# Eight turns of an attention layer: a loop of three rounds of two turns, or all eight written out

## The chip, the cores and the metric

One Trainium2 chip, one core of it. The time is device microseconds of one execution of the whole kernel; the number given for a kernel is the median of its runs. The kernel is written directly to the five engines: TensorE (matmuls and transposes), VectorE, ScalarE, GpSimd, and SyncE, whose queue issues transfers. Each engine has its own list of instructions and meets the others only through semaphores.

## What is computed

Three layers over a sequence of 1024 rows of width 1024, in float32: a retention layer with four heads, a layer of windowed attention with sixteen heads, and a layer with two branches of causal attention. The change lies in the third. Cut to what matters:

```python
h = rms_norm(x, g_pre, eps)
qa, ka, va, fa, za, qb, kb, vb, zb, gates = split(h @ w_in)
log_f = log_sigmoid(fa + b_forget)
# branch "fox": 8 heads of 64, softmax(q k^T / 8 + c_t - c_s), c = cumsum(log_f), causal
ya = fox_attention(qa, ka, va, log_f) * silu(za)
# branch "diff": 4 heads, two score matrices each, rope on q and k
yb = rms_norm((softmax(q1 k1^T) - lam * softmax(q2 k2^T)) @ vb, g_subln) * 0.8 * silu(zb)
merged = sigmoid(gate_a) * (ya @ w_branch[0]) + sigmoid(gate_b) * (yb @ w_branch[1])
out = x + rms_norm(merged @ w_out, g_post)
```

## The kernel before, in words

`build` runs the layers one behind the other: `retention_layer`, `window_layer`, `branches_layer`. Products in full precision are made from a high and a low part of each operand (`products`, L82 to L92): three matmuls of 128x512 for each of eight blocks of the inner dimension, so 24 a tile of 128 rows.

`branches_layer` calls `attend` (both attention branches) and `merge` (gates, output product). In `attend` the heads are worked off in eight **turns**: fox pair 0, diff head 0, fox pair 1, diff head 1, and so on to diff head 3 (`PAIRS` is 4). A fox turn does two heads of 64, a diff turn one head with two score matrices. A turn goes through eight **tiles** t of 128 query rows. In tile step t TensorE does the scores of tile t of this turn (`scores`, L1934), transposes the probabilities of tile t - 1 and multiplies them by the values (`transpose_probs`, `values`), and, put in between in pieces, projects tile t of the *following* turn (`project`, L1864), whose q and k are transposed too (`transpose_qk`). At t = 0 "tile t - 1" is the last tile of the turn before, so turns overlap by a step or two.

Each engine has its own function for one turn: `turn_sync` (L1800), `turn_pool` (L1839), `turn_pe` (L1933), `turn_act` (L2092), `turn_dve` (L2251). SyncE loads the weights of a coming turn (L1772), the row of decay sums of a fox turn (L1776) and stores finished columns (L1808). ScalarE copies projections and q, k out of PSUM (`copy_projection` L2019 to L2026, `copy_qk` L2040), splits weights into high parts and takes the exponentials; VectorE adds decay and mask to the scores while it takes the row maximum (`logits`, L2326 to L2342), splits off the low parts, and scales; GpSimd adds the mask to the diagonal blocks (L1845) and takes inverse roots (L1851).

`in_turns` (L1616) hands the turns to such a function. Before, it calls the body for the first turn (fox 0) as plain text, opens a loop on the engine of `PAIRS - 1` = 3 rounds with the text of two turns in it (diff i, then fox i + 1), and calls the body for the last turn (diff 3) as plain text again. All five engines have this loop, each its own, and none waits for another at its end. A `Turn` (L1579) carries whether it is fox, a register or none, and a fixed offset; `number` (L1594) makes a semaphore count or a row of DRAM from it, a plain integer where there is no register and a sum with the register otherwise:

```python
def number(self, per, plus):
    return self.ahead * per + plus if self.reg is None else self.reg * per + (self.ahead * per + plus)
```

`at_least` (L157) leaves a wait out where the count is an integer of 0 or less. The retention layer has a loop of its own over the four heads (L338 on TensorE, L437 on ScalarE, L560 on VectorE); the window layer and `merge` are written out.

Of the kernel before, what the change touches and what calls it, by code (L numbers as in the profile page):

```python
# [53 lines left out]
PAIRS = 4  # L54
# [1560 lines left out]

def in_turns(eng, body):  # L1616

    body(Turn(True, None, 0), None, Turn(False, None, 0))
    with eng.Fori(0, PAIRS - 1) as i:
        body(Turn(False, i, 0), Turn(True, i, 0), Turn(True, i, 1))  # L1620
        body(Turn(True, i, 1), Turn(False, i, 0), Turn(False, i, 1))
    body(Turn(False, None, PAIRS - 1), Turn(True, None, PAIRS - 1), None)

def attend(nc, x, ident, dram, hT, w_raw, w_at, rstd, qkT_fox, gates_0, yT_dram, y_raw, w_br_raw, ahead_in):
# [16 lines left out]
    with ExitStack() as ctx:  # L1642
# [126 lines left out]
        def _(sp):  # L1769
# [30 lines left out]
            def turn_sync(turn, prev, following):  # L1800
                for t in range(steps(following)):
# [19 lines left out]
                    if t == 2 and not turn.fox and following:  # L1821
# [3 lines left out]
                        load_c(following)  # L1825

            in_turns(sp, turn_sync)
            for n in range(2):
                sp.wait_ge(y_out[n], 16 * PAIRS * TILES)

        @block.gpsimd
        def _(pool):
            pool.memset(minus_half[:], -0.5).then_inc(consts_set, 1)
            pool.memset(ones, 1.0).then_inc(consts_set, 1)
            pool.memset(zero[:], 0.0).then_inc(consts_set, 1)
            pool.wait_ge(consts_set, 3)
            pool.wait_ge(const_in, 144)

            def turn_pool(turn, prev, following):  # L1839
                def diagonal(t):  # L1840

                    if t == 0:
                        pool.wait_ge(c_in, turn.number(16, 16))
                    at_least(pool, logits_done, turn.tiles(t - 1))
                    pool.tensor_tensor(c_diag[:, t % 2], c_row[:, :, t * P:(t + 1) * P],  # L1845
                                       causal[:].rearrange("p (a n) -> p a n", a=1).broadcast_to([P, 2, P]), ALU.add).then_inc(cd_done, 1)

                def inverse_root(turn, t):
                    pool.wait_ge(oms_done, turn.number(TILES, t + 1))
                    at_least(pool, orstd_done, turn.number(TILES, t))  # L1850
                    pool.tensor_tensor(o_pow[:], o_ms[:], minus_half[:], ALU.pow).then_inc(opow_done, 1)  # L1851

                for t in range(steps(following)):
                    if turn.fox and t < TILES:
                        diagonal(t)
                    last = ago(turn, prev, t, 1)
                    if last and not last[0].fox:
                        inverse_root(*last)

            in_turns(pool, turn_pool)  # L1860

        @block.tensor
        def _(pe):
# [69 lines left out]
            def turn_pe(turn, prev, following):  # L1933
# [56 lines left out]
                for t in range(steps(following)):  # L1990
# [19 lines left out]
                    if t < TILES:  # L2010
                        project(following or GATES, t, range(7, KT))

            in_turns(pe, turn_pe)

        @block.scalar
# [860 lines left out]
```

## Time and profile before

| what | us |
| --- | --- |
| median of three runs | 2452.34 |
| the three runs | 2446.66, 2452.34, 2452.53 |
| the profiled execution | 2451.77 |
| its span, first to last instruction | 2449.7 |
| TensorE busy in it | 2296.2 |
| scores of the eight turns begin at | 1461.64, 1541.79, 1618.12, 1699.13, 1777.41, 1858.86, 1935.20, 2014.44 |

Times in the profile count from the first instruction. The loop runs from 1541.79 us (diff 0) to 2014.44 us (diff 3 begins): it goes round at 1699.13 and 1858.86 us. PE is TensorE's matmuls, PEld its weight loads, DVE VectorE, ACT ScalarE, POOL GpSimd, SP SyncE; a q behind an engine's name (PEldq, ACTq) is an instruction that its sequencer handles alone, such as a branch. "PEclk" is the granted clock of TensorE as a share of 2.4 GHz; 0.50 is 1.2 GHz.

### The profile page before, as it was taken

Reading aid. Unit: us, or ns where it says so; the run is one execution under the profiler, and the core shown is the slowest. Engines: PE = TensorE matmul, PEld = TensorE weight load, DVE = VectorE, ACT = ScalarE, POOL = GpSimd, SP = SyncE. Lnnn points to the kernel's source line nnn. Section 1 sums busy time; section 2 is a strip of 40 time slices with the busy share of each in tenths; the row PEclk is TensorE's granted clock in tenths of the full one; section 3 lists DMA queues with packets and bytes.
Section 4 is the critical chain, followed back from the end, with each engine's and each line's share of the span. In section 5 each row is a group of like instructions: output and inputs, shape, how many; then the busy total and the mean of one; then the engine's idle time right before and its main releaser. Section 6 shows DMA issues by size and latency. Waiting matters only on the chain. (4 is left out here: it accounts for less than half of the span.)

```text
span 2449.7 us, 33964 instructions
## 1 busy us (share of the span) xinstructions
PE 2296.2 (94%) x11898; PEld 1836.2 (75%) x11898; DVE 1115.6 (46%) x3122; ACT 886.0 (36%) x2276; POOL 202.7 (8%) x315
## 2 busy tenths in 40 slices
PE   6999999999979997999989799999999999799998
PEld 5888888888858877677767687767767676688876
DVE  4355264352552114445543335665665665533342
ACT  4142241340442113545542233544444444423232
POOL 1000000000000000122110000010010100101013
PEclk9999999999989999999999899999999999899999
DMA  4111111111144213011134401111011102334322
GB/s 140 37 52 52 67 46 62 43 60 36 49 165 164 78 64 117 9 50 50 50 115 133 163 9 50 59 42 43 25 43 59 43 12 72 113 89 120 96 95 86
DMA packets 125298, 175.10 MB, mean 71 GB/s; under 512 B 7576, under 2 KB 73176, under 8 KB 123616
## 3 DMA queue, kind: packets, MB, share of 16 engines
q1 hardware_dynamic: 119088, 157.39, 19.7%
q10 hardware_dynamic: 6064, 15.84, 1.7%
q8 instruction: 82, 1.34, 0.2%
q14 instruction: 64, 0.52, 0.1%
HBM read 143.79 MB, written 29.42 MB: 71 GB/s over the span
## 5 line engine op out<-in xcount | busy, mean ns | idle before, releaser
L91 PE MATMUL heads_p_ps<-ret_w_second_hi_sb,ret_hT_hi_sb 128*128 128x512 f32 x384 | 150.7, 392 | 0.8 <-DVE ret_w_second_lo_sb L515 0.8
L91 PE MATMUL heads_p_ps<-ret_w_second_lo_sb,ret_hT_hi_sb 128*128 128x512 f32 x384 | 149.7, 390 | 0.0
L91 PE MATMUL heads_p_ps<-ret_w_second_hi_sb,ret_hT_lo_sb 128*128 128x512 f32 x384 | 149.4, 389 | 0.0
L91 PE MATMUL att_proj_ps<-br_w_second_hi_sb,br_hT_hi_sb 128*128 128x512 f32 x272 | 117.4, 431 | 2.6 <-DVE br_w_second_lo_sb L2169 2.6
L91 PE MATMUL att_proj_ps<-br_w_second_lo_sb,br_hT_hi_sb 128*128 128x512 f32 x272 | 106.9, 393 | 0.0
L91 PE MATMUL att_proj_ps<-br_w_second_hi_sb,br_hT_lo_sb 128*128 128x512 f32 x272 | 106.7, 392 | 0.0
L2129 ACT ACTIVATE br_x_sb<-br_x_sb,att_max_neg_sb 128x256 f32<-128x256 f32 (+7 forms) x128 | 97.8, 767 | 14.0 <-DVE att_max_neg_sb L2342 13.7
L2608 ACT ACTIVATE mrg_yT_hi_sb<-br_y_raw_sb 128x1024 fp32r<-128x1024 f32 x32 | 33.9, 1060 | 142.3 <-PE mrg_b_ps L2539 119.7
L91 PEld LDWEIGHTS heads_p_ps<-ret_w_second_hi_sb,ret_hT_hi_sb 128*128 128x128 f32 x384 | 72.0, 188 | 17.3 <-issue 2.4
L91 PEld LDWEIGHTS heads_p_ps<-ret_w_second_lo_sb,ret_hT_hi_sb 128*128 128x128 f32 x384 | 72.1, 188 | 15.6
L91 PEld LDWEIGHTS heads_p_ps<-ret_w_second_hi_sb,ret_hT_lo_sb 128*128 128x128 f32 x384 | 72.1, 188 | 15.2
L2539 PE MATMUL mrg_b_ps<-mrg_w_br_hi_sb,mrg_yT_hi_sb 128*128 128x256 f32 x256 | 74.3, 290 | 9.2 <-DVE mrg_w_br_lo_sb L2700 8.4
L91 PE MATMUL swa_p_ps<-swa_w_first_hi_sb,swa_hT_hi_sb 128*128 128x512 f32 x160 | 70.5, 441 | 10.5 <-DVE swa_qn_sb L1425 7.0
L91 PE MATMUL att_proj_ps<-br_w_fox_hi_sb,br_hT_hi_sb 128*128 128x512 f32 x144 | 65.4, 454 | 13.2 <-ACT att_vz_fox_sb L2026 7.8
L1959 PEld LDWEIGHTS att_t_ps<-all_ident_sb,br_x_sb 128*128 128x128 f32 x432 | 47.5, 141 | 35.8 <-issue 24.7
L414 ACT ACTIVATE ret_w_second_hi_sb<-early_w_kv_sb 128x512 fp32r<-128x512 f32 x52 | 28.5, 622 | 126.2 <-PE heads_p_ps L91 126.2
L2539 PE MATMUL mrg_b_ps<-mrg_w_br_lo_sb,mrg_yT_hi_sb 128*128 128x256 f32 x256 | 73.4, 287 | 0.0
L2539 PE MATMUL mrg_b_ps<-mrg_w_br_hi_sb,mrg_yT_lo_sb 128*128 128x256 f32 x256 | 73.4, 287 | 0.0
L2722 DVE TENSOR_TENSOR mrg_sig_sb<-mrg_b_ps,mrg_sig_sb 128x512 f32<-128x512 f32 x32 | 22.0, 689 | 112.5 <-PE mrg_b_ps L2539 112.3
L841 DVE TENSOR_TENSOR early_x_rows_sb<-ret_out_y_ps,early_x_rows_sb 128x512 f32<-128x512 f32 x16 | 10.9, 688 | 133.8 <-PE ret_out_y_ps L768 133.8
L319 POOL TENSOR_TENSOR heads_o_rstd_sb<-heads_o_ms_sb,heads_minus_half_sb 128x1 f32<-128x1 f32 x32 | 17.6, 550 | 645.9 <-ACT heads_o_ms_sb L503 645.9
L1959 PE MATMUL att_t_ps<-all_ident_sb,br_x_sb 128*128 128x128 f32 x432 | 68.2, 282 | 2.4 <-DVE br_x_sb L2274 1.3
(471 smaller groups left out, 6508.6 us busy)
## 6 DMA issues: line engine op xcount, KB each, us to landing
early_w_kv_sb<-a_w_blocks SPq DMA_DIRECT2D x28, 1024.0 KB, 5.4
all_w_block_sb<-w_turns SPq DMA_DIRECT2D x12, 2048.0 KB, 9.2
br_y_raw_sb<-branch_yT_dram SPq DMA_DIRECT2D x32, 512.0 KB, 4.2
ret_o_dram<-early_x_rows_sb ACTq DMA_DIRECT2D x32, 256.0 KB, 2.4
all_w_block_sb<-swa_turns SPq DMA_DIRECT2D x4, 2048.0 KB, 9.5
ret_out_o_rows_sb<-ret_o_dram ACTq DMA_DIRECT2D x6, 1024.0 KB, 5.2
x_dram<-early_x_rows_sb SPq DMA_DIRECT2D x12, 512.0 KB, 3.1
heads_v_sb<-x SPq DMA_DIRECT2D x8, 512.0 KB, 4.3
```

Of the source, the lines that this page charges most:

```text
L91: mm = pe.matmul(out, rows[a], w[b], start=(k == 0 and a + b == 0), stop=(k == KT - 1 and b == 1))
L319: pool.tensor_tensor(o_rstd[:, t % 2:t % 2 + 1], o_ms[:, t % 2:t % 2 + 1], minus_half[:], ALU.pow).then_inc(orstd_done, 1)
L414: act.activation(w_at(kind)(k)[0], w_raw[:, k % HALF, :], ACT.Copy).then_inc(w_hi, 1)
L841: dve.tensor_tensor(x_rows[:, t % 2, cols], p_y[t % 2][half][:], x_rows[:, t % 2, cols], ALU.add).then_inc(x_added, 1)
L1959: tr = pe.transpose(p_tr[b][:, j * P:(j + 1) * P], probs[:, t % 2, a, (lo + j) * P:(lo + j + 1) * P], ident[:])
L2129: act.activation(part, part, ACT.Exp, bias=max_neg[:, t % 2, a:a + 1], scale=SCALE, accum_out=p_sum[:, t % 2, a:a + 1]).then_inc(exp_done, 1)
L2539: mm = pe.matmul(p_br[b][:, n * QW:(n + 1) * QW], rows[i], w[j], start=(k + i + j == 0), stop=(k == PAIRS - 1 and j == 1))
L2608: act.activation(y_parts[t % 2][0][:], y_raw[:, t % RAWS], ACT.Copy).then_inc(y_hi, 1)
L2722: dve.tensor_tensor(sig[:, t % 2, :], p_br[t % 2][:], sig[:, t % 2, :], ALU.mult).then_inc(prod_done, 1)
```

## The change

`in_turns` calls the body eight times with plain integers in place of the loop. Every turn is then text of its own on each of the five engines; counts and DRAM rows are integers. The turns, their order, and what is done in each stay as they are.

```diff
 def in_turns(eng, body):
 
-    body(Turn(True, None, 0), None, Turn(False, None, 0))
-    with eng.Fori(0, PAIRS - 1) as i:
-        body(Turn(False, i, 0), Turn(True, i, 0), Turn(True, i, 1))
-        body(Turn(True, i, 1), Turn(False, i, 0), Turn(False, i, 1))
-    body(Turn(False, None, PAIRS - 1), Turn(True, None, PAIRS - 1), None)
+    turns = [None] + [Turn(fox, None, pair) for pair in range(PAIRS) for fox in (True, False)] + [None]
+    for prev, turn, following in zip(turns, turns[1:], turns[2:]):
+        body(turn, prev, following)
```

## Rows read from the trace of the kernel before

**Rows 1.** The page's first part: busy us, share of the span, instructions.

```profile
PE 2296.2 (94%) x11898; PEld 1836.2 (75%) x11898; DVE 1115.6 (46%) x3122; ACT 886.0 (36%) x2276; POOL 202.7 (8%) x315
```

**Rows 2.** Waits of TensorE, 1455 to 2110 us: total us, times, longest.

```profile
PE att_proj_ps L91 <- ACT att_vz_fox_sb L2026: 15.4, 10, 3.8
...
PE att_s_ps L1941 <- issue: 3.8, 2, 2.1
```

**Rows 3.** Whole turns (window, us, busy by engine, clock, DMA): second, third diff turn.

```profile
1699.10:1777.40 78.30, 75.33 (x395) 56.33 (x395) 47.60 (x196) 38.04 (x118) 4.19 (x6) 0.96 0.14 48
...
1858.90:1935.20 76.30, 73.67 (x395) 55.21 (x395) 47.52 (x196) 38.08 (x118) 4.18 (x6) 0.98 0.15 49
```

**Rows 4.** Same view: last steps of fox turns 1 to 4, first steps of diff turns.

```profile
1529.96:1541.79 11.83, 11.50 (x78) 8.25 (x78) 8.78 (x30) 6.51 (x15) 0.00 (x0) 1.00 0.03 8
1541.79:1552.19 10.40, 10.40 (x80) 8.30 (x80) 7.15 (x23) 5.34 (x15) 0.00 (x0) 1.00 0.47 146
1685.57:1699.13 13.56, 11.57 (x79) 8.26 (x78) 8.78 (x30) 6.51 (x15) 0.00 (x0) 1.00 0.05 13
1699.13:1711.39 12.26, 11.96 (x80) 9.44 (x81) 7.22 (x23) 5.33 (x15) 0.00 (x0) 0.86 0.51 164
1844.85:1858.86 14.01, 11.58 (x79) 8.26 (x78) 8.78 (x30) 6.51 (x15) 0.00 (x0) 1.00 0.05 13
1858.86:1869.27 10.41, 10.41 (x80) 8.32 (x81) 7.16 (x23) 5.34 (x15) 0.00 (x0) 1.00 0.44 146
2002.61:2014.44 11.83, 11.50 (x78) 8.24 (x77) 8.78 (x30) 6.51 (x15) 0.00 (x0) 1.00 0.03 7
```

**Rows 5.** Timeline of TensorE: start, us, instruction, idle time before it.

```profile
1699.13 0.49 PE L1941 MATMUL att_s_ps<-att_qkT_diff_sb 64*128 64x128 f32 x4 [1.66 <-issue]
...
1767.87 0.50 PE L91 MATMUL att_proj_ps<-br_w_fox_hi_sb,br_hT_hi_sb 128*128 128x512 f32 x1 [2.39 <-ACT att_vz_fox_sb L2026]
...
1858.86 0.49 PE L1941 MATMUL att_s_ps<-att_qkT_diff_sb 64*128 64x128 f32 x4 [2.11 <-issue]
...
2014.44 0.49 PE L1941 MATMUL att_s_ps<-att_qkT_diff_sb 64*128 64x128 f32 x4
```

**Rows 6.** Line 1619, the loop: ns min/median/max, first and last start.

```profile
L1619 POOLq COMPARE_BRANCH  x3: 40/50/55, 1668.7 to 1985.7; - x3
...
L1619 PEldq COMPARE_BRANCH  x3: 79/3332/3786, 1695.5 to 2012.5; - x3
...
L1619 DVEq COMPARE_BRANCH  x3: 60/68/72, 1696.6 to 2013.7; - x3
...
L1619 ACTq COMPARE_BRANCH  x3: 40/45/50, 1696.9 to 2013.9; - x3
```

**Rows 7.** Timeline of ScalarE: first activation of the first and second diff turn.

```profile
1541.98 0.38 ACT L2021 ACTIVATE att_qk_sb<-att_proj_ps 128x256 f32<-128x256 f32 x1 [0.40 <-PE att_proj_ps L91]
...
1700.05 0.38 ACT L2021 ACTIVATE att_qk_sb<-att_proj_ps 128x256 f32<-128x256 f32 x1 [2.86 <-issue]
```

**Rows 8.** Columns as rows 3: stretches with TensorE's clock at the low level.

```profile
1700.70:1704.10 3.40, 3.16 (x8) 2.51 (x9) 3.03 (x7) 2.76 (x7) 0.00 (x0) 0.50 0.00 0
...
1769.00:1772.30 3.30, 3.30 (x10) 2.41 (x9) 3.30 (x15) 0.00 (x0) 0.00 (x0) 0.50 0.00 0
...
2079.60:2086.40 6.80, 5.73 (x15) 4.48 (x16) 5.80 (x21) 1.70 (x5) 0.00 (x0) 0.50 0.00 0
```

**Rows 9.** Columns as rows 3: third to seventh step, first and second fox turn.

```profile
1482.97:1529.96 46.99, 46.76 (x288) 34.01 (x287) 27.14 (x115) 18.97 (x53) 2.94 (x4) 1.00 0.03 8
1638.52:1685.57 47.05, 46.88 (x289) 33.98 (x288) 27.22 (x115) 18.98 (x53) 2.94 (x4) 1.00 0.03 8
```

**Rows 10.** Line 338, the retention layer's loop on TensorE; columns as rows 6.

```profile
L338 PEldq COMPARE_BRANCH  x4: 76/218/244, 207.8 to 701.2; - x4
```

**Rows 11.** Columns as rows 3: one round of retention's loop, one of the third layer's.

```profile
212.10:376.50 164.40, 163.87 (x749) 134.84 (x749) 73.16 (x148) 50.56 (x111) 4.40 (x8) 1.00 0.15 52
1696.90:1856.20 159.30, 151.33 (x854) 111.62 (x853) 96.61 (x392) 73.06 (x221) 11.35 (x16) 0.98 0.13 41
```

## The prediction

> **What bounds the kernel now.** I read the page's first part, then the waits, then the third layer turn by turn and tile step by tile step. TensorE is busy 94% of the span [rows 1], so time can come only from its idle stretches or from stretches in which its clock is low. Among its waits in the third layer [rows 2] the largest is on ScalarE's copies of the projection, 15.4 us in 10 waits; the change touches none of these copies nor their order. The third largest, 3.8 us in two waits, is put down to "issue": TensorE waited for nothing that the profile shows.
>
> Whole turns tell where those two lie. The second diff turn takes 78.30 us and the third 76.30 [rows 3], for the same work. Single tile steps place the difference [rows 4]. The last step of a fox turn takes 11.83 us in the first turn (on the way into the loop) and 11.83 in the fourth fox turn (on the way out), but 13.56 and 14.01 in the two fox turns after which the loop goes round. The first step of a diff turn takes 10.40 and 10.41 us, but 12.26 after the first time round. Everything else repeats. On TensorE's own timeline the first scores after each time round start after 1.66 and 2.11 us of idle time, "issue" both times; the scores after the loop's end have none [rows 5].
>
> The instruction that stands there is the loop's compare and branch, line 1619 [rows 6]. On TensorE it runs three times: 3786 ns at most, 3332 as the median, 79 at least. It is taken twice, so the two long ones are the taken ones and the short one is the exit. Some of the 3.3 to 3.8 us is covered, since matmuls already handed over still run; 1.66 and 2.11 us are left as idle time. VectorE's and ScalarE's branches last 40 to 72 ns as instructions, but the first activation after them starts 2.86 us late for "issue", against 0.40 us behind TensorE at the loop's entry [rows 7]. So all three engines stop for about the same time, each for its own branch.
>
> **The change, part by part.** *Removed: two taken branches on each of five engines.* TensorE's share is read from rows 4. Last steps: 13.56 - 11.83 = 1.73 and 14.01 - 11.83 = 2.18, in sum 3.91 us. First steps: 12.26 - 10.40 = 1.86 us after the first time round and 10.41 - 10.40 = 0.01 after the second, so 1.87. The 1.86 us is a matter of the clock: in the 3.4 us behind the first idle stretch the granted clock is 0.50, the 1.2 GHz level, with 8 matmuls recorded [rows 8]; behind the second one the step shows 1.00 and no loss [rows 4]. Sum: 3.91 + 1.87 = 5.78 us. ScalarE's and VectorE's stops lie beside TensorE's; if TensorE's alone went, they would hold its next step almost as long, but they go together. GpSimd is through its branch, 50 ns, at 1668.7 us the first time [rows 6], 30 us ahead of the turn change at 1699.13 [rows 5], so its branch is worth nothing; SyncE's queue holds transfers alone, dealt with next.
>
> *Removed: register arithmetic for counts and addresses.* In the loop every wait that depends on the round needs an instruction of its own ahead of it. What these are worth shows in the third to seventh step of a fox turn: 46.99 us written out, 47.05 in the loop [rows 9], in both with the clock at 1.00. That is 0.06 us a turn; for six looped turns at most 0.4 us. I take 0, since in steps where TensorE is 46.88 of 47.05 us busy the arithmetic runs ahead, hidden behind matmuls. SyncE's stores of finished columns and loads of weights lose their address arithmetic too; their cover is a tile step or more (five of them take 47 us in rows 9), and a store or a load that goes 0.1 us earlier finds nobody waiting. Only with that cover gone would it be worth 0.1 us a transfer.
>
> *Added: code.* Four turns of text (first, two in the loop, last) become eight. No instruction, order, buffer or wait of the computation moves, no wait is added, and no engine's queue gets anything new ahead of another instruction. What the trace cannot show is whether text read once stops the engines more often than text in a loop. From below: nothing, as in the first turn and at the loop's exit, where text is also read for the first time and the steps are the shortest of their kind [rows 4, 9]. From above: a stop like a taken branch at each of the six turn changes that the loop covers, 6 x 2.2 = 13 us. I take nothing, because the written-out turn is the nearest row: the same instructions, first read, without a stop.
>
> *Weighed against a rule.* In the retention layer the loop's branch on TensorE lasts 218 ns as the median, 244 at most [rows 10], a fifteenth of 3332; one round there holds 749 matmuls and 148 VectorE instructions, against 854 and 392 here [rows 11]. So a taken branch is not dear in itself, it is dear in this loop. The Trainium skill, Advanced Engine Details and Errata, section Control Flow Timing, puts a compare and branch at about 108 ns; by it the two branches would be worth 0.2 us and the sum would be 2451.6 us. Rows 6 are against it here: 3332 and 3786 ns.
>
> *Where the stall goes.* With the branch away, the first scores wait for what they wait for at the exit: nothing [rows 5]. Next late in the turn is the idle time that each of the three looped diff turns has in its last step (2.39 us ahead of the matmul at 1767.87, rows 5), part of rows 2's 15.4; it comes from the order of ScalarE's work and stays.
>
> **Sum.** The profiled execution took 2451.77 us (span 2449.7, 2.07 around it). 2451.77 - 5.78 = 2445.99, say 2446.0. Against the median of the runs shown, 2452.34, which is 0.57 above the profiled one, that is 0.26% less. The runs shown lie between 2446.66 and 2452.53, so one execution differs from the next by as much as this change is worth. About 0.3%, 7.4 us, is what a measurement of this kernel can tell from no change; my sum is 1.4 us short of it.
>
> **The rivals.**
> *More low clock goes than the one stretch.* Behind the first time round three more stretches of these turns have the low level, one of them behind the 2.39 us of rows 5; the first and the last stand in rows 8 (10 matmuls in 3.3 us, 15 in 6.8). The idle stretch of 2.11 us had no such stretch behind it, the shorter one of 1.66 us had: whether one follows is not told by the idle time alone. With 3.8 us less ahead, each of these can go or come, for 1.86 us apiece [rows 4]. If one or two go besides: 2446.0 - 1.9 = 2444.1, or 2442.3. For it: the kernel before reached 2446.66 in one run, so about 5.7 us of such luck exists. Against: as many could come.
>
> *The branch is not what holds the engines.* If the idle time belonged to something that comes with the work of a round, for instance transfers of weights at the turn's start, the text written out would keep it, and only arithmetic would go: 2451.4 to 2451.8. The same would come if the compiler kept a loop. For it: the profile names no releaser, and the page's rule above. Against: the same work at entry and exit has no such gap [rows 4, 5]. A partial form, in which the clock falls somewhere else in exchange, gives 2446.0 + 1.9 to 3.8, up to 2449.8.
>
> *Slower: the written-out text stops TensorE at the turn changes.* Place: the start of a turn, when all three engines go on to text of some 850 matmul and weight-load instructions that they have not read yet. Price: a stop as in rows 5, about 2 us, with 1.86 us of low clock behind some of them. The gain of 5.8 us is eaten by three such stops; with one at each of six turn changes it is 2446.0 + 13 = 2459. It decides from the third. For it: no long written-out run of these turns is in the trace. Against: the first turn and the turn behind the exit show none. The Trainium skill, Runtime: NRT & Kernel Launch, section Instruction fetch mechanics, speaks against it too: text read in order is fetched ahead, and crossing a block is mostly hidden.
>
> **How the numbers follow.** Forecast as summed, 2444.6 to 2448, 0.51. More low clock gone, 2442 to 2444.6: 0.38. Gap stays or the clock gives it back, 2448 to 2452: 0.06. Slower, from 2453 on, about 2459: 0.05. Faster by over 0.3% (below 2445.0) is the second case: 0.38. Within 0.3% are the first and third: 0.57. Slower: 0.05. The range takes in the first two cases, one low stretch more below and the exchange of the clock above: 2441 to 2449.5.
>
> **What would show it.** Right: no branch instruction of line 1619 in the trace; last steps of all fox turns but the final one at 11.8 us, first steps of all diff turns at 10.4; no "issue" among TensorE's waits in the third layer; third to seventh steps unchanged at 47.0 us; the layers ahead of the third one unchanged. Wrong: idle time on TensorE at turn starts with no releaser (text is waited for), or the 3.9 us of idle time gone and the span not, which would put the answer in the granted clock.

## The result and the profile after

The written-out kernel takes 2439.09 us (median of six runs, 2436.09 to 2440.33), the kernel before 2450.40 beside it (six runs, 2446.66 to 2454.11). The ratio is 0.9953, 95% interval 0.994 to 0.9966: 11.3 us less. The forecast was 2446.0 with a lower end of 2441.0: the sign is the forecast's, the size nearly twice its 5.8, and the time is below the range.

The profiled execution after took 2439.62 us, and its page begins:

```profile
span 2437.8 us, 33063 instructions
...
PE 2289.1 (94%) x11898; PEld 1833.1 (75%) x11898; DVE 1115.6 (46%) x3122; ACT 886.0 (36%) x2276; POOL 201.8 (8%) x315
```

The counts of matmuls, VectorE and ScalarE instructions are those of [rows 1]; 901 instructions are gone (33964 before), none of them of a kind that this line counts. TensorE's waits between 1453 and 2100 us:

```profile
PE att_proj_ps L91 <- ACT att_vz_fox_sb L2024: 14.7, 10, 3.8
...
PE att_o_ps L1986 <- DVE att_y_sb L2313: 6.0, 2, 3.4
...
PE att_t_ps L1957 <- DVE br_x_sb L2355: 3.1, 3, 1.3
```

"issue" is no longer among TensorE's waits [rows 2]; the wait for ScalarE's copies stays. The steps of the forecast, in the view of [rows 4], with the third to seventh step of the second fox turn between them:

```profile
1682.77:1694.60 11.83, 11.48 (x79) 8.25 (x78) 8.78 (x30) 6.50 (x15) 0.00 (x0) 1.00 0.02 6
1694.60:1704.85 10.25, 10.25 (x81) 8.31 (x80) 7.11 (x23) 5.33 (x15) 0.00 (x0) 1.00 0.54 170
1837.57:1849.40 11.83, 11.48 (x79) 8.25 (x78) 8.78 (x30) 6.50 (x15) 0.00 (x0) 1.00 0.02 7
1849.40:1859.65 10.25, 10.25 (x81) 8.31 (x80) 7.11 (x23) 5.33 (x15) 0.00 (x0) 1.00 0.50 166
1635.76:1682.77 47.01, 46.77 (x288) 34.01 (x288) 27.15 (x115) 18.99 (x53) 2.94 (x4) 1.00 0.03 8
```

The last fox steps are the 11.83 that was forecast, the losses by stop and by low clock are gone, and the fox steps 3 to 7 stay at 47.0 [rows 9]. But the first diff steps are 10.25, not 10.40 [rows 4]: something small is gone that was not in the sum.

**Where it went.** Three stretches of the span: ahead of the turns, the eight turns (first scores to the last step), and all behind them. First the kernel before, then the one after, with the columns of [rows 3]:

```profile
1461.64:2075.12 613.48, 585.90 (x3315) 432.27 (x3314) 372.97 (x1522) 281.62 (x838) 43.39 (x61) 0.98 0.14 46
2075.12:2449.72 374.60, 341.65 (x1873) 294.97 (x1872) 137.95 (x181) 119.03 (x228) 59.77 (x60) 0.96 0.32 98
1541.79:2014.44 472.65, 450.63 (x2557) 332.66 (x2556) 289.70 (x1176) 219.20 (x660) 34.04 (x48) 0.99 0.13 41
```

```profile
1459.64:2065.29 605.65, 579.52 (x3315) 428.90 (x3314) 372.44 (x1522) 281.25 (x838) 43.39 (x61) 0.99 0.14 46
1539.66:2004.60 464.94, 445.69 (x2558) 330.34 (x2557) 288.81 (x1176) 218.82 (x660) 34.08 (x48) 0.99 0.13 42
2065.29:2437.84 372.55, 340.98 (x1873) 295.12 (x1872) 138.17 (x181) 119.01 (x228) 58.86 (x60) 0.96 0.32 98
```

The last stretch begins where the last turn's last step begins. The turns up to there lost 613.48 - 605.65 = 7.83 us, of it 472.65 - 464.94 = 7.71 between the start of diff 0 and of diff 3, where the loop was (called the loop stretch below). In the last stretch (called the part behind the turns), where the change touched no instruction, 374.60 - 372.55 = 2.05 us went. Ahead, 1461.64 - 1459.64 = 2.00 us; the executions below show that this part is scatter. So there are three questions: is the forecast's 5.78 in the 7.7, what is the rest of the 7.7, and what are the 2 us in the part behind the turns.

### The profile page after: what moved, and what is told of

Read it like the earlier page. It is cut to its first block and busy times, and to the rows that moved or that the text cites. A ratio compares the mean times of both kernels' runs of the same rounds, so it can differ in the third digit from the quotient of the medians.

```text
span 2437.8 us, 33063 instructions
## 1 busy us (share of the span) xinstructions
PE 2289.1 (94%) x11898; PEld 1833.1 (75%) x11898; DVE 1115.6 (46%) x3122; ACT 886.0 (36%) x2276; POOL 201.8 (8%) x315
```

## The experiments

A theory of each run is told with what was expected of it. Beside medians, the loop stretch and the part behind the turns are read from each profiled execution, since the scatter of a whole execution (5 to 8 us between lowest and highest) is as large as what is looked for.

### One round instead of three: the arithmetic alone

```diff
-    with eng.Fori(0, PAIRS - 1) as i:
-        body(Turn(False, i, 0), ...)
+    with eng.Fori(0, 1) as i:
+        for n in range(PAIRS - 1):
+            body(Turn(False, i, n), Turn(True, i, n), Turn(True, i, n + 1))
+            body(Turn(True, i, n + 1), Turn(False, i, n), Turn(False, i, n + 1))
```

> The six looped turns written out, but inside a loop of a single round, so that every count and DRAM row still comes from a register (value 0) while no branch is ever taken. Theory A (taken branches and what the clock does behind them are the gain; register arithmetic is worth 0.6 us a diff turn, read from the changed kernel's steps, so 1.8 us, plus nothing in fox turns): about 2441 us, diff steps as long as before (first step 10.40, fourth 8.33, fifth 8.87), last steps of fox turns 11.83. Theory B (register arithmetic carries the half of the gain that the forecast lacked): 2444 to 2446 us. If it is 2450, the branches were nothing.

2440.24 us (five runs), ratio 0.9951, 0.9938 to 0.9965; loop stretch 464.80. It says nothing of the arithmetic: the program has 33078 instructions, 15 more than the written-out one, so a register that holds one value only was turned into plain integers. It is another execution of the kernel after.

### Whose stop is it: TensorE's loop alone, the other four alone

```diff
-def in_turns(eng, body):
+def in_turns(eng, body, looped=False):
+    if looped:
+        ...
+    ...
-            in_turns(pe, turn_pe)
+            in_turns(pe, turn_pe, looped=True)
```

The second kernel has `looped=True` for SyncE, GpSimd, ScalarE and VectorE instead.

> TensorE alone keeps the loop of three rounds; the other four engines are written out. Theory A: TensorE's own two stops come back, 1.7 and 2.2 us of idle time before the first scores of the second and third diff turn, with low clock behind one of them or none: 2444 to 2446 us, last fox steps 13.5 to 14.0 twice. Rival (the stops of ScalarE and VectorE are what TensorE felt): 2439 to 2441 us, no idle time there beyond 0.5 us.

> ScalarE, VectorE, GpSimd and SyncE keep the loop; TensorE is written out. Theory A: the scores come without a stop, but the next projection waits for ScalarE's copy, which comes some 2.9 us late, so 1.5 to 2.5 us of idle time stands there twice and the time is 2442 to 2446 us, with last fox steps at 11.83 and first diff steps at 12 or more. Rival (TensorE's branch alone matters): 2439 to 2440 us.

TensorE alone in the loop: 2445.84 us (11 runs), ratio 0.9982, 0.9973 to 0.9991. The other four: 2448.61 (11 runs), 0.9992, 0.9983 to 1.0001, above the 2442 to 2446 that was expected. Together the two gains are much less than the whole one. First fox 2's last step with TensorE in the loop, then diff 1's fourth and fifth steps together:

```profile
1683.21:1696.77 13.56, 11.58 (x79) 8.25 (x78) 8.78 (x30) 8.11 (x20) 0.00 (x0) 1.00 0.05 13
...
1721.65:1738.49 16.84, 16.84 (x88) 12.70 (x87) 9.84 (x45) 8.99 (x30) 1.39 (x2) 1.00 0.12 47
```

and with the other four in it, fox 2's last step, diff 1's first step, the same two steps, and TensorE's timeline behind the turn change:

```profile
1685.07:1696.91 11.84, 11.50 (x79) 8.25 (x78) 8.78 (x30) 6.51 (x15) 0.00 (x0) 1.00 0.02 6
1696.91:1709.68 12.77, 10.71 (x80) 8.32 (x80) 7.23 (x23) 5.34 (x15) 0.00 (x0) 1.00 0.40 127
...
1724.41:1741.62 17.21, 17.18 (x89) 12.71 (x88) 9.96 (x46) 9.02 (x30) 1.40 (x2) 1.00 0.14 54
```

```profile
1700.39 0.50 PE L91 MATMUL att_proj_ps<-br_w_fox_hi_sb,br_hT_hi_sb 128*128 128x512 f32 x1 [1.97 <-ACT att_vz_diff_sb L2031]
```

With its own loop TensorE stops in the last fox step, 13.56 as before. With the others' loop it passes there (11.84) and stands 1.97 us in the next step, waiting for the copy of a ScalarE that is late. So the stops lie beside each other, and either side alone keeps most of the loss, as the forecast had said of them: over the four steps at the two turn changes (last fox step and first diff step of each) 47.79 us with TensorE in the loop and 49.11 with the others, against 50.23 before and 44.16 after. The fourth and fifth diff steps tell something else: 17.21 with the other engines in the loop (17.21 before, too), 16.84 with TensorE alone in it (16.85 after). What is lost there does not come from TensorE's instructions but from the other engines': 0.18 us of it small stops of VectorE (below), and 0.18 us that stay with the branch told ahead (below), where these small stops are absent and the same two steps take 17.03 us.

### One time round less

```diff
-    with eng.Fori(0, PAIRS - 1) as i:
+    with eng.Fori(0, PAIRS - 2) as i:
...
+    body(Turn(False, None, PAIRS - 2), Turn(True, None, PAIRS - 2), Turn(True, None, PAIRS - 1))
+    body(Turn(True, None, PAIRS - 1), Turn(False, None, PAIRS - 2), Turn(False, None, PAIRS - 1))
```

> The loop goes two rounds and the third round's two turns are written out behind it, so each engine takes one branch back in place of two. Theory A (each round costs its stop of about 2 us, low clock behind it, and the looped turns their arithmetic): half to two thirds of the way back, 2443 to 2446 us, one last fox step of 13.5 to 14.0. Rival (the loss comes with having a loop at all, not with each round): near 2450 us. Rival (only text length matters): 2439 us.

2446.36 us (11 runs), ratio 0.9981, 0.9972 to 0.999, just above the 2443 to 2446 expected: about 40% of the gain for one taken branch of two. In its execution the second turn change is clean and the third round's first step is 10.25, the plain text's. But its loop stretch is 471.20, only 1.45 below the 472.65 of before: at the change from diff 2 to fox 3 the granted clock was 0.88, and these two steps took 27.46 us, against 26.0 to 26.4 in the profiled executions of before and after. That one low stretch gave back 1.1 to 1.4 us.

### The same loop with its branch told ahead

```diff
-    with eng.Fori(0, PAIRS - 1) as i:
+    with eng.bass.Fori(0, PAIRS - 1, engines=bass.OrderedEngineSet([eng.engine]), hint_back_edge=True) as i:
```

2444.01 us (11 runs, 2439.57 to 2447.19) beside 2450.28 for the kernel before: ratio 0.9974, 0.9965 to 0.9983, or 6.3 us less; 2441 to 2443 had been expected. The loop's line, as in [rows 6], then the last fox step and first diff step at both times round, and the loop stretch:

```profile
L1619 PEldq BRANCH_PREFETCH_HINT  x3: 31/31/50, 1541.6 to 1853.3; - x3
...
L1619 PEldq COMPARE_BRANCH  x3: 80/221/249, 1697.1 to 2008.4; - x3
```

```profile
1687.22:1699.04 11.82, 11.47 (x78) 8.24 (x77) 8.78 (x30) 6.50 (x15) 0.00 (x0) 1.00 0.02 6
1699.04:1709.43 10.39, 10.39 (x81) 8.30 (x80) 7.16 (x23) 5.33 (x15) 0.00 (x0) 1.00 0.46 149
1843.08:1854.91 11.83, 11.48 (x78) 8.24 (x77) 8.78 (x30) 6.51 (x15) 0.00 (x0) 1.00 0.02 6
1854.91:1865.34 10.43, 10.43 (x81) 8.31 (x80) 7.16 (x23) 5.34 (x15) 0.00 (x0) 1.00 0.46 146
...
1543.53:2010.32 466.79, 448.42 (x2558) 331.40 (x2557) 289.86 (x1176) 219.49 (x660) 34.11 (x48) 0.99 0.12 41
```

TensorE's taken branches fall from 3332 and 3786 ns to 221 and 249, both stops and the low clock behind the first one are gone, and the loop stretch is 466.79 against 472.65: 5.9 us. The four steps alone take 44.47 us against 50.23: 5.76, and 49.90 to 50.41 in five further executions of the loop told of below. Nothing but the announcement was added, so what the taken branches of before waited for was the text at their target, which arrives in time when it is asked for ahead. The rest of the 5.9 is mixed: VectorE's small stops are gone too (0.5 us in three rounds), and the change from diff 1 to fox 2 took 26.52 us in this execution, against 26.23 before. The written-out kernel's stretch, 464.94, is another 1.85 us shorter: that is what the branch does not explain.

The announcement has a price of its own. Behind the loop's exit VectorE stands once, with nothing late, in the second step of diff 3:

```profile
2025.34 0.29 DVE L2267 SCALAR_TENSOR_TENSOR att_z_silu_sb<-att_z_e_sb,att_vz_diff_sb 128x128 f32<-128x128 f32 x1 [2.63 <-issue]
```

Neither the kernel before nor the one after has this stop. Here it cost TensorE only 0.1 us (the next step is 7.58 in place of 7.49). That text behind the loop is not at hand at the exit would fit; no run tests it.

### The third layer alone

Loop, written out, and loop told ahead once more, with the first two layers left out: x stands in place of their result and the factors of the norm are 1.

```diff
-            retention_layer(nc, ident, dram, early)
-            window_layer(nc, ident, dram, early, stats)
+        skip_two_layers(nc, ident, dram, w_block, stats)
         branches_layer(nc, ident, dram, w_block, stats, dram["out"])
```

> The third layer alone, with its loops; the first two layers are left out (rows of x in place of their result, factors of 1). Beside its written-out twin it takes away the variation of the layers ahead. It should take about 1050 us; what counts is the distance to the twin.

> The third layer alone, turns written out, first two layers left out. Theory A (stops 3.9, low clock 1.9, arithmetic 2.1, read from the two traces): 7 to 9 us less than its looped twin. Rival (the loops cost more in most executions than in the one that was profiled, since stops or the clock behind them vary): 10 to 12 us less. Rival (part of the 11 us came in the layers ahead of the change): 6 us less or under.

> The third layer alone with hinted loops, first two layers left out. The distance to the written-out twin is the price of register arithmetic by itself: theory A 1.5 to 2.5 us; the forecast's reading (arithmetic hidden) 0 to 0.4 us. The distance to the looped twin is the price of the stops and of the clock behind them: theory A 5 to 7 us.

Medians of five runs: 1094.21 (1091.47 to 1094.58) in the loop, 1087.18 (1085.17 to 1089.03) written out, 1092.67 (1088.84 to 1094.54) told ahead. Loop stretch, part behind, and (for the last two) the first seven steps of the second diff turn; loop, written out, told ahead:

```profile
184.99:657.41 472.42, 450.62 (x2557) 332.90 (x2556) 290.12 (x1176) 219.60 (x660) 33.95 (x48) 0.99 0.12 41
718.14:1089.93 371.79, 339.88 (x1873) 293.57 (x1872) 137.95 (x181) 119.20 (x228) 58.80 (x60) 0.96 0.31 99
```

```profile
340.81:402.18 61.37, 61.15 (x341) 46.41 (x340) 36.80 (x164) 30.71 (x99) 3.46 (x5) 1.00 0.17 60
185.66:651.06 465.40, 447.19 (x2557) 331.43 (x2557) 289.16 (x1176) 218.84 (x660) 33.90 (x48) 0.99 0.12 42
711.77:1083.40 371.63, 340.86 (x1873) 294.78 (x1872) 138.92 (x181) 119.08 (x228) 57.92 (x60) 0.96 0.31 99
```

```profile
345.51:407.22 61.71, 61.56 (x340) 46.39 (x339) 36.88 (x164) 30.74 (x99) 3.46 (x5) 1.00 0.17 59
190.16:656.78 466.62, 447.09 (x2558) 330.16 (x2557) 289.60 (x1176) 219.35 (x660) 33.89 (x48) 0.99 0.12 41
```

By the stretch, stops and clock are worth 472.42 - 466.62 = 5.8 us and the rest 466.62 - 465.40 = 1.2 us. The rest is seen at the clock of 1.00 in steps without a stop: 61.71 - 61.37 = 0.34 us in seven steps of one diff turn, so 1.0 in three diff turns. By the medians the shares are the other way round, 1.5 and 5.5 us. The spread of the told-ahead kernel, 5.7 us, is as large as that difference, and its profiled execution lost 3.3 us ahead of the turns (first scores at 108.75, against 105.46 and 105.81). Another 1 us of the distance lies behind its loop stretch: VectorE's stop at the exit, 2.41 us here, makes the fifth step of diff 3 9.56 us long in place of 8.62. This case takes the stretches, and its medians do not confirm them. In the part behind the turns loop and written-out text take the same in sum, 371.79 and 371.63: the 2 us of the whole kernel are not there.

### Copies, empty instructions, and 160 small ones

Copies of both kernels, to tell scatter from effect:

> The kernel before once more, for a second profiled execution. Open are some 3 to 4 us of the 11 that neither the turns of the profiled executions (7.8 us) nor the third layer alone (7.0 us) show. Theory V (the loops' price varies: the clock falls behind both stops in many executions): the turns from the first scores to the last step of the last turn take 613 to 616 us, against 605.5 to 606.0 written out. Theory E (it lies elsewhere, in low clock of the layers ahead or of the tail and merge): turns again 612.5 to 613.5, and 1461 us or more ahead of them or 374 us or more behind.

> The changed kernel once more, for a second profiled execution. Both theories: turns 605.5 to 606.0 us. Theory E: less than 1460.5 us ahead of the turns and less than 373 us behind them; theory V: the stretches ahead and behind as in the kernel before, 1461 and 374.

> The kernel before a third time. As for the second: theory V turns of 613 to 616 us, theory E turns of 612.5 to 613.5 and the rest of the distance outside them.

> The changed kernel a third time. As for the second: turns 605.5 to 606.0 us; under theory E the sum of the stretches ahead and behind is 2 to 4 us below that of the kernel before in the mean over three executions of each, under theory V it is the same within 1 us.

The copies of before took 2448.30 and 2447.41 us (11 runs each), ratios 0.9992 (0.9983 to 1.0001) and 0.9995 (0.9986 to 1.0004); those of after 2439.13 and 2440.47 (five each), 0.9957 and 0.9964. Over three executions each, the turns average 613.10 and 605.45 us. Ahead of the turns nothing differs: 1456.35 to 1461.64 against 1459.16 to 1461.74.

Then the place of the text behind the turns. The trace of before has one small thing that speaks for it: VectorE stands 0.5 us for itself, with nothing late, ahead of the product at line 2315, in the seventh step of the last turn. Its timeline before and after:

```profile
2069.26 0.35 DVE L2315 SCALAR_TENSOR_TENSOR att_y_sb<-att_o_ps,att_o_rstd_sb,att_z_silu_sb 128x128 f32<-128x128 f32 x1 [0.48 <-DVE att_o_rstd_sb L2293]
```

```profile
2059.08 0.35 DVE L2313 SCALAR_TENSOR_TENSOR att_y_sb<-att_o_ps,att_o_rstd_sb,att_z_silu_sb 128x128 f32<-128x128 f32 x1
```

First 60 or 120 empty instructions (`nop`) per engine at the start of the third layer were to shift the text:

```diff
+            for _ in range(60):
+                dve.nop()
```

> The kernel before with 60 empty instructions on each engine at the third layer's start, so that all text behind them lies 60 instructions further on. What counts is the stretch from the last turn's last step to the end: 373.6 to 375.2 us in three executions of the kernel before, 371.2 to 372.6 in four of the written-out text. Theory P (where the text behind the turns happens to lie decides): the stretch moves out of the 373.6 to 375.2, and lies elsewhere again with 120. Theory L (the loop itself leaves something behind): 373.6 to 375.2 as before. The turns, 612.6 to 613.5 us before, stay over 610 under both.

> As the one with 60, with 120 empty instructions. Theory P: a stretch behind the turns that differs by over 1 us from 374.4 in at least one of the two; theory L: 373.6 to 375.2.

> The changed kernel with 60 empty instructions on each engine at the third layer's start. Theory P: the stretch behind the turns leaves 371.2 to 372.6 us with 60 or with 120. Theory L: it stays there. The turns stay at 605.3 to 606 us unless text is late inside them.

> As the one with 60, with 120 empty instructions. Theory P: a stretch of over 372.6 us in at least one of the two; theory L: 371.2 to 372.6 us.

They left no instruction in the trace, and in the loop the stop stood at the same instruction: the text was not shifted, and they tell nothing of it. They are further executions: 374.69 and 374.25 us behind the turns in the loop, 373.71 and 372.13 written out. Then real ones, 80 small copies on VectorE and 80 on ScalarE at the same place:

```diff
+            for n in range(80):
+                act.activation(qk[:, n:n + 1], ident[:, n:n + 1], ACT.Copy)
...
+            for n in range(80):
+                dve.tensor_copy(rot[:, n:n + 1], ident[:, n:n + 1])
```

> The kernel before with 80 small copies (128x1, into columns that are written again later) on VectorE and 80 on ScalarE at the third layer's start, so that these two engines' text behind them lies 80 instructions further on. They cost some us ahead of the turns, which don't count here. Theory P (where the text behind the turns lies decides): VectorE's 0.5 us stop ahead of its scaling of the sixth output tile of the last turn is gone or stands at another instruction, and the stretch from the last turn's last step to the end leaves 373.6 to 375.2 us. Theory L (the loop leaves it behind): stop and stretch stay.

> The changed kernel with the same 80 small copies on VectorE and ScalarE. Theory P: a stop of about 0.5 us without a releaser or behind VectorE's own last instruction turns up somewhere in VectorE's written-out text, and the stretch behind the turns leaves 371.2 to 373.7 us, or the one of the looped kernel does. Theory L: 371.2 to 373.7 us. The turns stay at 605.3 to 607 us under both.

VectorE's waits on itself between 1455 and 2110 us, in the kernel before, then the shifted loop (where these two products have no such wait), then the shifted written-out text:

```profile
DVE att_o_gap_sb L2289 <- DVE att_o_high_sb L2287: 0.9, 3, 0.3
...
DVE att_y_sb L2315 <- DVE att_o_rstd_sb L2293: 0.5, 1, 0.5
```

```profile
DVE br_x_sb L2239 <- DVE br_x_sb L2236: 0.4, 1, 0.4
```

```profile
DVE att_y_sb L2317 <- DVE att_o_rstd_sb L2295: 0.5, 1, 0.5
...
DVE br_x_sb L2237 <- DVE br_x_sb L2234: 0.4, 1, 0.4
```

The 0.5 us stop went out of the loop kernel. In the written-out one a stop of that length came in, at the same line but in another turn (third step of diff 1, 1717.07 us); the 0.3 us stops of the loop, one a round, went too. So these belong to where an instruction lies in the text, not to the loop. The stops at the turn changes do not: ScalarE's text was shifted by 80 as well, and its first activations there still start 2.52 and 2.54 us late. Counting all records of VectorE's queue in the traces, 768 lie between the two stops of the shifted written-out kernel, 513 between the last two of the kernel with one time round less, and, the loop's text counted once, 639 between the first and the last of the kernel before: within one, all are multiples of 128. Such even spacing fits text that is fetched in blocks; the fetch itself is not seen.

The part behind the turns is 371.99 us in the shifted loop (373.57 to 375.19 in the five others of that text) and 373.79 in the shifted written-out kernel (371.15 to 373.71 in the six others). The second can't come from its stop, which lies far ahead of that part. The first can: from the start of the last step to the last products with the values the kernel before, the one after and the shifted loop show

```profile
2075.12:2096.44 21.32, 14.45 (x65) 10.42 (x64) 13.81 (x42) 9.00 (x25) 1.39 (x2) 0.84 0.01 3
```

```profile
2065.29:2085.27 19.98, 13.36 (x64) 9.60 (x64) 13.47 (x42) 9.01 (x25) 1.39 (x2) 0.90 0.02 5
```

```profile
2073.01:2092.95 19.94, 13.38 (x64) 9.63 (x64) 13.44 (x42) 9.01 (x25) 1.39 (x2) 0.89 0.01 4
```

## Why the prediction was right or wrong

**The 5.78 us: right, in place, cause and size.** Stops of 3.91 us and a low clock of 1.87 us were forecast for the two taken branches. With the branches told ahead the four steps at the turn changes are 5.76 us shorter and stand at 11.82, 10.39, 11.83 and 10.43; the medians differ by 6.3. The stops lie beside each other, as the forecast said: leave one side's and most of it stays.

**The register arithmetic: the step that failed first.** The forecast put it at 0, "at most 0.4 us", from the third to seventh steps of fox turns alone [rows 9]. It is about 1.5 us. The first seven steps of a diff turn take 61.71 to 61.77 us with the branch told ahead (six turns in two executions) and 61.28 to 61.37 written out: 0.4 us a turn. The second to seventh steps of a fox turn take 55.71 to 55.77 and 55.63 to 55.68 (one 55.73): 0.1 us a turn. With TensorE alone in the loop both are the written-out ones, so it is not TensorE's own arithmetic. The kernel before shows the way it takes, as diff 3 is plain text there too. First diff step, looped (scores at 1541.79), then plain (2014.44):

```profile
L160 DVEq ALU_OP  x2: 40/46/52, 1542.3 to 1542.4; - x2
...
1542.52 0.15 DVE L2326 COPY att_held_sb<-att_lam_neg_sb 128x1 f32<-128x1 f32 x1 [1.39 <-PE att_s_ps L1941]
...
1545.84 0.68 DVE L2274 COPY br_x_sb<-att_t_ps 128x512 f32<-128x512 f32 x1
...
1546.02 1.22 PE L1959 MATMUL att_t_ps<-all_ident_sb,br_x_sb 128*128 128x128 f32 x8
```

```profile
2014.98 0.15 DVE L2326 COPY att_held_sb<-att_lam_neg_sb 128x1 f32<-128x1 f32 x1 [1.10 <-PE att_s_ps L1941]
...
2018.26 0.68 DVE L2274 COPY br_x_sb<-att_t_ps 128x512 f32<-128x512 f32 x1
...
2018.67 1.03 PE L1959 MATMUL att_t_ps<-all_ident_sb,br_x_sb 128*128 128x128 f32 x8
```

In the loop VectorE has two register instructions ahead of its first work on the new scores, in diff 3 none. It begins 0.73 us behind the scores in place of 0.54, is still 0.23 us late at its copy of transposed probabilities (4.05 and 3.82), and TensorE's eight transposes, the last four of which need the bank that this copy empties, take 1.22 us in place of 1.03. The step is 10.40 in place of 10.26. For the other steps that lose time this way is argued, not followed.

The trace had a row for it:

```profile
2014.44:2024.70 10.26, 10.26 (x81) 8.32 (x80) 7.11 (x23) 5.33 (x15) 0.00 (x0) 1.00 0.50 159
```

The bound from fox turns was carried to diff turns that had their own written-out counterpart, unread. VectorE's small stops in the loop, 0.5 us in all, were at nothing in the forecast too.

**The text behind the turns: the second term at nothing, and 2.1 us shorter.** Over five executions of the loop's text and six of the written-out one, the part behind averages 374.46 and 372.35 us. No instruction there is changed. Two places hold 1.7 of the 2.1 us.
- From the start of the last step to the last products with the values: 21.22 and 20.07 us on average. VectorE's 0.5 us stop lies one step ahead; TensorE waits there for ScalarE's copy of a projection, which in turn waited for VectorE: 2.97 us, 2.63 after, and the granted clock of the stretch is 0.84 against 0.90. It goes with the stop: 20.83 to 21.33 in the six executions in which VectorE stops there, 19.94 to 20.52 in all others of the whole kernel, among them TensorE alone in the loop (19.99) and the shifted loop (19.94).
- Two tiles' products in `merge`, from 2290.69 us before: 8.90 and 8.34 us. They take 8.75 to 9.00 in all eleven executions with TensorE in a loop, the third layer alone included (8.98), and 8.34 in all nine with TensorE written out. TensorE waits there for a sigmoid of ScalarE, and ScalarE had waited for a transfer of rows (4.76 us before, 3.87 after). Why that goes with TensorE's loop is open.

The remaining 0.4 us is within the scatter of these executions.

**The added text: rightly taken as nothing in the turns.** No turn change of the written-out kernel has a stop, so the rival on the slower side, a stop at each, did not come. The Trainium skill, Runtime: NRT & Kernel Launch, section Instruction fetch mechanics, says that text read in order is fetched ahead and that a taken branch to text outside the present window waits for a fetch. The traces agree on both for the stops (none written out; 3332 ns in the loop, 221 when told ahead). Where it calls the cost of crossing a block mostly hidden, the 0.3 and 0.5 us stops of VectorE may be the part that is not; their even spacing speaks for it, and no run here shows a fetch.

**More low clock goes: the right time for the wrong reason.** This rival's 2442 to 2444.6 was nearest to the time, by luck: the low clock is not what made the rest of the turns' gain. It went, as forecast, behind the first stop. At the change from diff to fox it comes and goes at little cost: these two steps together take 26.19 us before at a clock of 0.93, 26.13 and 26.38 after at 0.93 and 0.94, 26.02 after at 1.00.

**The sum.** In the loop stretch 5.76 us of stops and low clock, 0.5 of VectorE's small stops and about 1.5 of arithmetic make 7.8, against 7.71 measured. By the profiled executions (three of each kernel) 613.10 - 605.45 = 7.65 us went in the turns, and 2.1 behind them: 9.75 us. The medians say 11.3 against the kernel before, and 9.2 and 6.9 copy against copy (2448.30 - 2439.13 and 2447.41 - 2440.47). The sum lies among these; nothing finer can be told. Of the 6.9 us between 2446.0 and 2439.09, then, 4.0 are the terms at nothing (9.75 - 5.78), 1.4 come from starting at the one execution of 2451.77 and not at the median of 2450.40, and 1.5 stay unexplained within the scatter.

## What to carry to other kernels

Before a loop is costed, look at its taken branch on each engine and at the first instruction behind it: that is where the stop shows. Announcing the branch ahead gives the stop back with one instruction a round, but look behind the loop's exit too, where VectorE then stopped for 2.4 to 2.6 us. Bound the arithmetic of a loop by kinds of turn: compare each kind with a written-out turn of the same kind, on the engine whose result the bounding engine waits for. Where a change moves text, expect a microsecond or two elsewhere, and run a copy of each kernel before a rest of that size is explained.

## What was not expected of the hardware

A taken branch on TensorE took 3332 and 3786 ns, and 221 and 249 with the target announced at the start of the round, some 155 us ahead. The Trainium skill, Advanced Engine Details and Errata, section Control Flow Timing, has about 108 ns for a compare and branch; by the traces that is near the exit (79 and 80 ns), below the taken branch told ahead (221) and far below the one that is not. VectorE's own stops of 0.3 to 0.5 us moved with 80 instructions put far ahead of them, and lie at distances that are multiples of 128 records, within one, in three kernels. With the branches told ahead VectorE stopped 2.4 to 2.6 us behind the loop's exit, which no other kernel shows. A copy of a kernel, run beside it, came out 0.05 to 0.08% from it.
